# Mamba-2 prefix states: two x tiles per sum, in three fp32r products, with the parts made on VectorE

## Chip, cores and metric

One Trainium2 chip, all 8 cores, one launch. Each core works on its own 128 prompt tokens, one decode token, and the whole prompt in front of its own tokens. The metric is the device time in microseconds of the slowest core; lower is better.

## What is computed

One hybrid decoder layer in fp32. The part that matters here is the chunked Mamba-2 scan: every core needs the state that all earlier tokens leave behind, which it rebuilds from the prompt itself. Cut to that part, the reference is:

```python
xbc = silu(causal_conv(sxbc, buf_s, conv_s_w, conv_s_b))   # width-4 row convolution
xs, bm, cm = split(xbc)                                    # 2048 x, 512 B, 512 C channels
da = dt * a; cs = cumsum(da); seg = cs_l - cs_s
decay = exp(cs_last - cs)
st = einsum('bclgn,bclghp->bcghpn', b, x * dt * decay)     # the state sums
y  = (scores * exp(seg)) @ xdt + (c @ h_prev) * exp(cs)    # the scan of the own tokens
```

Four groups of 8 heads; the prefix has 7 chunks of 128 tokens (`NPC` = 7, `PRE` = 896). Each group has one B tile and four x tiles of 128 channels, so there are 16 x tiles and 4 B tiles.

## The kernel before

The program is one long list of weight tiles. After a head part (memory keys, values, queries) come 80 main steps, s = 0 to 79. In each, TensorE multiplies one tile of own columns (`own_tile`, L1187, 16 fp32 instructions into one of two banks `ob0`, `ob1` in turn) and then a quarter of a prompt row tile (`row_part`, L1205, 18 fp32r products into `xp`). Four steps make one row tile b of `X_TILES`: per group the B tile, then four x tiles, so b = 1 is B, 2 to 5 are x, 6 is B and so on up to b = 20, the last x tile. Then 44 further steps (s = 80 to 123) are own tiles alone, for the output projections.

Every engine walks the same steps in program order, and all hand-overs are semaphores. For a row tile b with first step 4b:

- VectorE, step 4b: `keep_row` (L831) moves `xp` to `x_raw`; ScalarE `begin_conv` (L563) makes the first tap; VectorE `row_taps` (L854, one instruction for each of three taps, L861) the rest; ScalarE `finish_row` (L572) applies SiLU.
- TensorE, end of steps 4b+2 and 4b+3: `turn_prefix` (L1239) transposes the row in two halves of 4 and 3 chunks into `m0`.
- VectorE, steps 4b+3 and 4b+4: `keep_turned` (L864) moves each half to SBUF: a B tile by a copy (L873), an x tile times its decay (L876).
- TensorE, end of step 4b+4: `sum_state` (L1251), 7 fp32 products of 128 columns, one per chunk, each two instructions in the trace (L1255).
- VectorE, step 4b+5: the sum goes from `m0` to `h_t` (L1133), which releases `m0` for the next tile's transposes and counts for the scan (`pe.wait_ge(st_read, ...)`, L1327).

The last tile (b = 20) has its own places: transposes at steps 84 and 85, sum at 86. The scan of group g (`ssd`, L968 on VectorE, L1311 on TensorE) sits at places of its own (`at_ssd`, L155); for the last group these are steps 84 to 92. It has, at VectorE step 86, two instructions of 1024 elements (L994, L998); GpSimd's three products for the decode token (L726 to L729) start when VectorE's L1022 of step 85 is done; TensorE's products of the scan (L1332) follow step 89's tile. The differences of the decays (L989, eight instructions, then two Exp on ScalarE, L673) stand at `at_seg` (L161), for groups 1 to 3 at steps 35, 55 and 75.

VectorE also reads the own tiles out of their banks (`finish`, L768), in the step after the tile. A tile's bank is taken again two steps later, and TensorE waits until it was read (L1372). GpSimd makes `row_lo` in every step (L706). Weights come by DMAs from SyncE, six tiles ahead.

Of the kernel before, what the change touches and what calls it, by code (L numbers as in the profile page):

```python
# [29 lines left out]
P = 128  # L30
# [121 lines left out]
def at_state(b): return at_conv(b) + (4 if b < LAST_X else 6)  # L152
# [8 lines left out]
def at_seg(g):  # L161
    return AT_SAM_VALUES + 2 if g == 0 else at_ssd(g - 1, 3) + 4
# [36 lines left out]

class Steps:  # L200
# [13 lines left out]
def build_program():  # L214
    nc = bass.Bass("TRN2", target_bir_lowering=False)
# [27 lines left out]
    with ExitStack() as ctx:  # L243
# [38 lines left out]
        room = sb("room", [P, 2 * ROW + 2 * PRE])  # L282
# [53 lines left out]
        b_tok, xw = room[:, 2 * ROW:2 * ROW + PRE], room[:, 2 * ROW + PRE:]  # L336
        n_even, n_odd, n_t0 = room[:, 0:ROW], room[:, ROW:2 * ROW], room[:, 2 * ROW:3 * ROW]
        n_t = [n_t0, n_t1[:]]
        rs_own, rs_mem = rs_row[:, PRE:], room[:, 3 * ROW:3 * ROW + NM]
# [45 lines left out]
        turned, xw_kept, st_done, st_read = (sem(n) for n in ("turned", "xw_kept", "st_done", "st_read"))  # L385
        att_scored, att_biased, att_exp, att_normed = (sem(n) for n in ("att_scored", "att_biased", "att_exp", "att_normed"))
# [352 lines left out]
        def _(dve):  # L739
# [114 lines left out]
            def row_taps(b):  # L854

                n = X_TILES[b]
                dve.wait_ge(cv_begun, b)
                for j in range(1, KS):
                    if j > 1:
                        dve.wait_ge(conv_step, 3 * (b - 1) + j - 1)  # L860
                    dve.scalar_tensor_tensor(cv[:, 4:], x_raw[:, 4 - j:ROW - j], pc_of(C_SW, n * KS + KS - 1 - j), cv[:, 4:],  # L861
                                             ALU.mult, ALU.add).then_inc(conv_step, 1)

            def keep_turned(b, half):  # L864
# [4 lines left out]
                if x_tiles_before(b):  # L869
                    dve.wait_ge(st_done, x_tiles_before(b))  # L870
                src = m0[:, 0:(c1 - c0) * P]
                if n >= ZT:
                    dve.tensor_copy(b_tok[:, c0 * P:c1 * P], src).then_inc(xw_kept, 1)  # L873
                else:
                    dve.wait_ge(decay_ready, 2)
                    dve.tensor_tensor(xw[:, c0 * P:c1 * P].rearrange("p (c h d) -> p c h d", h=2, d=HD),  # L876
                                      src.rearrange("p (c h d) -> p c h d", h=2, d=HD),
                                      decay[:, c0:c1, 2 * n:2 * n + 2].unsqueeze(3).to_broadcast([P, c1 - c0, 2, HD]),
                                      ALU.mult).then_inc(xw_kept, 1)

# [169 lines left out]
            for u in range(NT + 1):  # L1050
# [75 lines left out]
                for b in range(1, NX):  # L1126
                    for half in range(2):
                        if s == at_turn(b, half) + 1:
                            keep_turned(b, half)
                    if s == at_state(b) + 1 and X_TILES[b] < ZT:  # L1130
                        n = X_TILES[b]
                        dve.wait_ge(st_done, x_tiles_before(b + 1))
                        dve.tensor_copy(h_t[:, n * P:(n + 1) * P], m0[:, 384:512]).then_inc(st_read, 1)  # L1133
# [8 lines left out]
                for g in range(GROUPS):  # L1142
                    ssd(g, s)
            dve.wait_ge(res_root, 1)
# [8 lines left out]
        def _(pe):  # L1153
# [85 lines left out]
            def turn_prefix(b, half):  # L1239
# [5 lines left out]
                if half == 0 and x_tiles_before(b):  # L1245
                    pe.wait_ge(st_read, x_tiles_before(b))
# [4 lines left out]
            def sum_state(b):  # L1251

                pe.wait_ge(xw_kept, 2 * b)
                for c in range(NPC):
                    mm = pe.matmul(m0[:, 384:512], chunk(b_tok, c), chunk(xw, c), start=c == 0, stop=c == NPC - 1)  # L1255
# [55 lines left out]
            def ssd(g, s):  # L1311
# [12 lines left out]
                if s == at_ssd(g, 2):  # L1324
                    pe.wait_ge(ssd_prep, 4 * (g + 1))
                    pe.wait_ge(ssd_mixed, 2 * (g + 1))
                    pe.wait_ge(st_read, 4 * (g + 1))  # L1327
# [28 lines left out]
            for t in range(NT):  # L1356
# [56 lines left out]
                for b in range(1, NX):  # L1413
                    if s == at_state(b) and X_TILES[b] < ZT:
# [7 lines left out]
            pe.wait_ge(st_read, ZT)  # L1422
# [98 lines left out]
```

## Time and profile before

| | us |
|---|---|
| median of 3 runs | 613.37 (613.17 to 613.8) |
| the profiled execution, slowest core | 613.18 |
| its span on that core (core 1), first to last instruction | 611.3 |
| spans of the eight cores | 608.3 to 611.3 |
| TensorE busy | 600.2 |
| VectorE busy | 333.9 |
| ScalarE busy | 192.7 |
| GpSimd busy | 110.5 |

A busy time is the time in which the engine has at least one instruction under way. Matmuls overlap in the array, so the cost of one in a run of matmuls is the distance between starts, not the duration that its row gives. Times in the rows are microseconds from the start of the span on core 1, unless a row is of another core.

### The profile page before, as it was taken

How to read it: one execution, taken by the hardware profiler on the slowest of the kernel's cores; microseconds unless marked ns; L12 is line 12 of the kernel's file. 1: busy time of each engine (PE TensorE's matmuls, PEld its weight loads, DVE VectorE, ACT ScalarE, POOL GpSimd, SP SyncE). 2: the span in 40 equal slices, each digit the busy share in tenths (PEclk: the TensorE clock that was granted, in tenths of full speed). 3: DMA queues.
4: the chain of work that ended last, by engine and by line, in shares of the span. 5: the costliest groups of instructions: out<-in, count | busy, mean ns of one | idle time of the engine just before them, and what ended most of it. 6: DMA issues, size and time to landing. Idle time of an engine off the chain costs nothing.

```text
span 611.3 us, 12887 instructions; the slowest of 8 cores (608.3 to 611.3 us)
## 1 busy us (share of the span) xinstructions
PE 600.2 (98%) x4622; PEld 584.5 (96%) x4622; DVE 333.9 (55%) x655; ACT 192.7 (32%) x315; POOL 110.5 (18%) x115
## 2 busy tenths in 40 slices
PE   7999999999999999999999999999999999999995
PEld 7997889999999999999999999999999999999995
DVE  3779578474343377466647547564643664654112
ACT  5466632242424242124412112441232252401002
POOL 0000012111111131133214113321311340120001
PEclk8999999999999999999999999999999999999999
DMA  7997665575324334454334445344444543869991
GB/s 230 336 329 237 194 196 212 194 223 183 103 87 164 93 125 130 130 171 138 130 123 130 130 128 164 140 131 129 130 130 128 163 117 105 259 207 305 300 296 72
DMA packets 28733, 105.33 MB, mean 172 GB/s; under 512 B 3936, under 2 KB 5632, under 8 KB 28160
## 3 DMA queue, kind: packets, MB, share of 16 engines
q1 hardware_dynamic: 28528, 103.99, 53.1%
q8 instruction: 38, 0.62, 0.4%
q10 hardware_dynamic: 144, 0.52, 0.4%
q14 instruction: 23, 0.19, 0.1%
HBM read 99.66 MB, written 4.85 MB: 171 GB/s over the span
## 4 chain that ended last, share of the span: by engine, by line
PE 94%; DVE 2%; DMA 1%; issue 1%; ACT 1%; DVEq 0%; SPq 0%; ACTq 0%
PE xp L1219 37%; PE ob L1201 33%; PE xp L1201 5%; PE m L1255 4%; PE m L1248 3%; DMA kv_room<-mem 1%; PE ob L1163 1%; PE xp L1163 1%; PE m L1332 1%; PE ob L1178 1%; PE xp L1166 1%; PE ob L1183 1%; PE ob L1166 1%; PE xp L1235 1%; PE m L1280 1%
## 5 line engine op out<-in xcount | busy, mean ns | idle before, releaser
L1201 PE MATMUL ob<-u_own,raw 128*128 128x129 f32 (+1 forms) x1408 | 172.6, 276 | 0.5 <-DVE own_q L783 0.3
L1201 PEld LDWEIGHTS ob<-u_own,raw 128*128 128x128 f32 x1408 | 165.4, 191 | 4.2 <-issue 4.1
L706 POOL TENSOR_TENSOR row_lo<-raw,row_hi 128x256 fp32r<-128x256 f32 x80 | 72.2, 902 | 376.7 <-ACT row_hi L550 376.5
L1219 PE MATMUL xp<-u_hi,row_hi 128*128 128x344 f32 x480 | 108.4, 334 | 0.0
L1219 PE MATMUL xp<-u_hi,row_lo 128*128 128x344 f32 x480 | 101.6, 320 | 0.0
L1219 PE MATMUL xp<-u_lo,row_hi 128*128 128x344 f32 x480 | 101.6, 320 | 0.0
L861 DVE SCALAR_TENSOR_TENSOR room<-room,par_sb 128x1028 f32<-128x1028 f32 x60 | 83.7, 1395 | 25.5 <-ACT room L570 21.3
L550 ACT ACTIVATE row_hi<-raw 128x256 fp32r<-128x256 f32 x80 | 33.2, 415 | 196.5 <-PE xp L1219 190.2
L1219 PEld LDWEIGHTS xp<-u_lo,row_hi 128*128 128x128 f32 x480 | 80.7, 188 | 0.0
L1219 PEld LDWEIGHTS xp<-u_hi,row_lo 128*128 128x128 f32 x480 | 80.4, 188 | 0.0
L1219 PEld LDWEIGHTS xp<-u_hi,row_hi 128*128 128x128 f32 x480 | 77.2, 189 | 0.0
L844 DVE TENSOR_TENSOR room<-xp,rs_row 128x1032 f32<-128x1032 f32 x21 | 25.9, 1232 | 50.0 <-PE xp L1219 46.2
L876 DVE TENSOR_TENSOR room<-m,decay 128x512 f32<-128x512 f32 (+1 forms) x32 | 20.0, 625 | 48.5 <-PE m L1248 47.3
L1201 PE MATMUL ob<-own,raw 128*128 128x129 f32 x352 | 40.8, 275 | 0.0
L1201 PEld LDWEIGHTS ob<-own,raw 128*128 128x128 f32 x352 | 40.1, 192 | 0.5 <-issue 0.5
L570 ACT ACTIVATE room<-room,par_sb 128x1032 f32<-128x1032 f32 x20 | 25.0, 1250 | 30.9 <-DVE room L850 30.4
L575 ACT ACTIVATE room<-room 128x896 f32<-128x896 f32 x20 | 19.1, 953 | 47.1 <-DVE room L861 47.1
L751 DVE TENSOR_TENSOR kv_lo<-raw,kv_hi 128x1024 fp32r<-128x1024 f32 x16 | 20.4, 1279 | 14.5 <-ACT kv_hi L542 13.6
L1255 PE MATMUL m<-room 128*128 128x128 f32 x224 | 27.6, 275 | 0.0
L1255 PEld LDWEIGHTS m<-room 128*128 128x128 f32 x224 | 26.9, 191 | 0.0
L542 ACT ACTIVATE kv_hi<-raw 128x1024 fp32r<-128x1024 f32 x16 | 17.0, 1060 | 17.4 <-PE ob L1166 6.4
L1248 PE MATMUL m<-consts_sb,room 128*128 128x128 f32 x140 | 21.9, 273 | 0.3 <-issue 0.3
(275 smaller groups left out, 641.0 us busy)
## 6 DMA issues: line engine op xcount, KB each, us to landing
raw<-w_main SPq DMA_DIRECT2D x80, 640.0 KB, 4.2
raw<-w_out SPq DMA_DIRECT2D x44, 512.0 KB, 5.4
raw<-w_head SPq DMA_DIRECT2D x23, 512.0 KB, 9.8
x_row_sb<-x_row SPq DMA_DIRECT2D x4, 896.0 KB, 13.4
kv_room<-cs_rows SPq DMA_DIRECT2D x4, 512.0 KB, 6.1
kv_room<-mem SPq DMA_DIRECT2D x2, 512.0 KB, 8.0
own<-keys SPq DMA_DIRECT2D x1, 1024.0 KB, 6.1
own<-vals SPq DMA_DIRECT2D x1, 1024.0 KB, 7.5
```

Source lines behind the costliest of these rows:

```text
L550: act.activation(row_hi[s % ROW_SLOTS][:], raw[t % RAW_SLOTS][:, KT * P:], ACT.Copy).then_inc(row_high, 1)
L570: act.activation(cv, x_raw, ACT.Identity, scale=pc_of(C_SW, n * KS + KS - 1), bias=pc_of(C_SB, n)).then_inc(cv_begun, 1)
L575: act.activation(cv[:, 4:4 + PRE], cv[:, 4:4 + PRE], ACT.Silu).then_inc(cv_ready, 1)
L706: pool.tensor_tensor(row_lo[r][:], raw[t % RAW_SLOTS][:, KT * P:], row_hi[r][:].bitcast(F32), ALU.subtract).then_inc(row_low, 1)
L751: dve.tensor_tensor(kv_lo[j % KV_SLOTS][:], raw[t % RAW_SLOTS][:, 0:KT * P], kv_hi[j % KV_SLOTS][:].bitcast(F32), ALU.subtract).then_inc(k ...
L844: dve.tensor_tensor(pieces(x_raw), xp[:, :, 0:PIECE], pieces(rs_row), ALU.mult).then_inc(x_kept, 1)
L861: dve.scalar_tensor_tensor(cv[:, 4:], x_raw[:, 4 - j:ROW - j], pc_of(C_SW, n * KS + KS - 1 - j), cv[:, 4:], ALU.mult, ALU.add).then_inc(co ...
L876: dve.tensor_tensor(xw[:, c0 * P:c1 * P].rearrange("p (c h d) -> p c h d", h=2, d=HD), src.rearrange("p (c h d) -> p c h d", h=2, d=HD), d ...
L1201: mm = pe.matmul(bank(t)[:, 0:n], raw[t % RAW_SLOTS][:, k * P:(k + 1) * P], v, start=k == 0 and first_out(t), stop=k == KT - 1 and last_ou ...
L1219: mm = pe.matmul(xp[:, p, 0:PIECE], wt, u[:, k, p * PIECE:(p + 1) * PIECE], start=k == 0 and n == 0, stop=k == KT - 1 and n == 2)
L1248: tr = pe.transpose(chunk(m0, c % 4), chunk(cv[:, 4:], c), ident)
L1255: mm = pe.matmul(m0[:, 384:512], chunk(b_tok, c), chunk(xw, c), start=c == 0, stop=c == NPC - 1)
```

## The change

Two neighbouring x tiles share one sum: their parts lie side by side (256 columns), and B and x are each split into a high fp32r part and the rest, so that one sum is three products (high by high, high by rest, rest by high) of 7 chunks each. For an x tile, VectorE keeps the decayed half in a small `xw` and then makes `x_hi` (a copy) and `x_lo` (a subtraction): for the first half behind the scan's part of step 4b+3, for the second between the first and second row tap of the next tile; for the last tile both halves behind the scan's part of steps 85 and 86. For a B tile both parts are made straight from `m0`. The sum stands at step 4b+5 (4b+4 before), at 88 for the last tile (86 before), and only for odd x tiles. The decay differences of groups 1 to 3 move to steps 38, 58 and 78. Buffers are laid out anew; the room set aside for GpSimd's DMA descriptors shrinks (the kernel issues no DMA there).

```diff
-def at_state(b): return at_conv(b) + (4 if b < LAST_X else 6)
+def at_state(b): return at_conv(b) + (5 if b < LAST_X else 8)
 def at_seg(g):
-    return AT_SAM_VALUES + 2 if g == 0 else at_ssd(g - 1, 3) + 4
+    return AT_SAM_VALUES + 2 if g == 0 else at_ssd(g - 1, 3) + 7
+def pairs_before(b):
+    return x_tiles_before(b) // 2
+def ends_pair(b):
+    return 0 <= X_TILES[b] < ZT and X_TILES[b] % 2 == 1
-    nc = bass.Bass("TRN2", target_bir_lowering=False)
+    nc = bass.Bass("TRN2", target_bir_lowering=False, dynamic_dma_scratch_size=1024)
...
+        b_hi, b_lo = (sb(n, [P, PRE], F32R) for n in ("b_hi", "b_lo"))
+        xw = sb("xw", [P, 4 * P])
+        x_hi, x_lo = (sb(n, [P, NPC, 2, P], F32R) for n in ("x_hi", "x_lo"))
...
             (row_taps, in the loop over the taps j)
+                    if j == 1 and b > 1 and at_turn(b - 1, 1) + 1 == at_conv(b) and X_TILES[b - 1] < ZT:
+                        split_turned(b - 1, 1)
             (keep_turned)
-                if x_tiles_before(b):
-                    dve.wait_ge(st_done, x_tiles_before(b))
                 if n >= ZT:
-                    dve.tensor_copy(b_tok[:, c0 * P:c1 * P], src).then_inc(xw_kept, 1)
+                    if pairs_before(b):
+                        dve.wait_ge(st_done, pairs_before(b))
+                    part = slice(c0 * P, c1 * P)
+                    dve.tensor_copy(b_hi[:, part], src).then_inc(b_high, 1)
+                    dve.wait_ge(b_high, 2 * (n - ZT) + half + 1)
+                    dve.tensor_tensor(b_lo[:, part], src, b_hi[:, part].bitcast(F32), ALU.subtract).then_inc(xw_kept, 1)
                 else:
                     dve.wait_ge(decay_ready, 2)
+                    if x_tiles_before(b) or half:
+                        dve.wait_ge(x_low, 2 * x_tiles_before(b) + half)
...
+            def split_turned(b, half):
+                m = x_tiles_before(b)
+                c0, c1 = (0, 4) if half == 0 else (4, NPC)
+                x = xw[:, 0:(c1 - c0) * P].rearrange("p (c d) -> p c d", d=P)
+                dve.wait_ge(xw_kept, 2 * (b - 1) + half + 1)
+                if pairs_before(b):
+                    dve.wait_ge(st_done, pairs_before(b))
+                dve.tensor_copy(x_hi[:, c0:c1, m % 2, :], x).then_inc(x_high, 1)
+                dve.wait_ge(x_high, 2 * m + half + 1)
+                dve.tensor_tensor(x_lo[:, c0:c1, m % 2, :], x, x_hi[:, c0:c1, m % 2, :].bitcast(F32), ALU.subtract).then_inc(x_low, 1)
             (VectorE's steps)
-                    if s == at_state(b) + 1 and X_TILES[b] < ZT:
+                    if s == at_state(b) + 1 and ends_pair(b):
                         n = X_TILES[b]
-                        dve.wait_ge(st_done, x_tiles_before(b + 1))
-                        dve.tensor_copy(h_t[:, n * P:(n + 1) * P], m0[:, 384:512]).then_inc(st_read, 1)
+                        dve.wait_ge(st_done, pairs_before(b + 1))
+                        dve.tensor_copy(h_t[:, (n - 1) * P:(n + 1) * P], m0[:, 256:512]).then_inc(st_read, 1)
...
                 for g in range(GROUPS):
                     ssd(g, s)
+                for b in range(1, NX):
+                    if X_TILES[b] < ZT and (s == at_turn(b, 0) + 1 or b == LAST_X and s == at_turn(b, 1) + 1):
+                        split_turned(b, s - at_turn(b, 0) - 1)
             (sum_state, on TensorE)
                 pe.wait_ge(xw_kept, 2 * b)
-                for c in range(NPC):
-                    mm = pe.matmul(m0[:, 384:512], chunk(b_tok, c), chunk(xw, c), start=c == 0, stop=c == NPC - 1)
+                pe.wait_ge(x_low, 2 * x_tiles_before(b + 1))
+                for n, (bt, x) in enumerate(((b_hi, x_hi), (b_hi, x_lo), (b_lo, x_hi))):
+                    for c in range(NPC):
+                        mm = pe.matmul(m0[:, 256:512], chunk(bt, c), x[:, c, :, :], start=n == 0 and c == 0, stop=n == 2 and c == NPC - 1)
                 mm.then_inc(st_done, 1)
             (turn_prefix, the scan and the end: counts of pairs in place of tiles)
-                if half == 0 and x_tiles_before(b):
-                    pe.wait_ge(st_read, x_tiles_before(b))
+                if half == 0 and pairs_before(b):
+                    pe.wait_ge(st_read, pairs_before(b))
-                    pe.wait_ge(st_read, 4 * (g + 1))
+                    pe.wait_ge(st_read, 2 * (g + 1))
```

## Rows read from the trace of the kernel before

**Rows 1.** The page: busy time of TensorE, and its granted clock in 40 slices.
```profile
PE   600.2 (98%) x4622; PEld 584.5 (96%) x4622; DVE 333.9 (55%) x655; ACT 192.7 (32%) x315; POOL 110.5 (18%) x115
...
PEclk8999999999999999999999999999999999999999
```
**Rows 2.** The chain that ended last, around step 40 (start, length, what, count).
```profile
306.93 1.56 PE m L1255 x14
308.49 1.82 PE ob L1201 x16
```
**Rows 3.** Timeline of TensorE in the head part: fp32r products of 256 columns.
```profile
26.25 2.08 PE L1163 MATMUL xp<-mem_hl,kv_hi 128*128 128x256 f32 x16
...
29.13 2.08 PE L1163 MATMUL xp<-mem_hl,kv_hi 128*128 128x256 f32 x16
```
**Rows 4.** Single lines of VectorE (count, ns min/median/max), and two of its groups.
```profile
L955 DVE TENSOR_SCALAR kv_room<-kv_room,small x1: 353/353/353, 189.2 to 189.2; 128x256 f32<-128x256 f32 x1
...
L989 DVE TENSOR_SCALAR kv_room<-kv_room,cs_own x32: 276/281/286, 211.3 to 495.0; 128x128 f32<-128x128 f32 x32
...
L1007 DVE TENSOR_TENSOR own<-own,kv_room 128x512 f32<-128x512 f32 x4 | 2.8, 693 | 1.0 <-DVE kv_room L1002 1.0
L873 DVE COPY room<-m 128x512 f32<-128x512 f32 x4 | 2.8, 690 | 9.1 <-PE m L1248 9.1
L873 DVE COPY room<-m 128x384 f32<-128x384 f32 x4 | 2.2, 558 | 0.0
```
**Rows 5.** Timeline of VectorE in step 39: one instruction behind another without a wait.
```profile
297.56 0.69 DVE L876 TENSOR_TENSOR room<-m,decay 128x512 f32<-128x512 f32 x1 [1.72 <-PE m L1248]
298.17 0.95 DVE L1038 RECIPROCAL own_q<-own_q 128x129 f32<-128x129 f32 x1
```
**Rows 6.** Timeline of steps 40 to 42.
```profile
302.12 1.98 PE L1201 MATMUL ob<-u_own,raw 128*128 128x133 f32 x16
302.20 1.23 DVE L844 TENSOR_TENSOR room<-xp,rs_row 128x1032 f32<-128x1032 f32 x1 [1.82 <-PE xp L1219]
...
305.79 4.35 DVE L861 SCALAR_TENSOR_TENSOR room<-room,par_sb 128x1028 f32<-128x1028 f32 x3 [0.93 <-ACT room L570]
...
307.58 1.47 POOL L706 TENSOR_TENSOR row_lo<-raw,row_hi 128x256 fp32r<-128x256 f32 x1 [4.25 <-ACT row_hi L550]
...
310.07 0.28 DVE L794 COPY t_ch<-ob 128x133 f32<-128x133 f32 x1
...
312.97 1.95 PE L1201 MATMUL ob<-u_own,raw 128*128 128x129 f32 x16
```
**Rows 7.** Timeline of steps 80 to 89, where the last row tile meets the scan.
```profile
520.76 4.07 DVE L861 SCALAR_TENSOR_TENSOR room<-room,par_sb 128x1028 f32<-128x1028 f32 x3 [1.28 <-ACT room L570]
...
527.52 0.63 PE L1248 MATMUL m<-consts_sb,room 128*128 128x128 f32 x4 [0.29 <-issue]
...
531.99 1.04 POOL L726 TENSOR_TENSOR sam_late<-sam_late,small 128x512 f32<-128x512 f32 x1 [26.82 <-DVE small L1022]
532.88 1.24 DVE L994 TENSOR_TENSOR kv_room<-kv_room 128x1024 f32<-128x1024 f32 x1
532.99 2.02 POOL L727 TENSOR_TENSOR sam_late<-kv_room,small 128x512 f32<-128x512 f32 x1
534.04 2.06 DVE L998 TENSOR_TENSOR kv_room<-kv_room,own_q 128x1024 f32<-128x1024 f32 x1
540.20 0.44 PE L1332 MATMUL m<-kv_room 128*64 128x128 f32 x4
```
**Rows 8.** Timeline of TensorE on core 7, its clock there, and two spans with clocks.
```profile
10.40 0.36 PE L1163 MATMUL xp<-mem_hl,kv_hi 128*128 128x256 f32 x1 [2.31 <-ACT mem_hl L589]
...
13.00:14.00 1.00, 1.00 (x7) 1.00 (x6) 0.66 (x2) 1.00 (x3) 0.00 (x0) 0.50 1.04 288
...
core 0: 609.2 us, clock 0.998
...
core 7: 610.6 us, clock 0.996
```

More of the change, by code:

```diff
@@ L281, in build_program @@
         kv_room = sb("kv_room", [P, 4096])
-        room = sb("room", [P, 2 * ROW + 2 * PRE])
+        room = sb("room", [P, 2 * ROW])
+        with nc.sbuf_tensor("norm_room", [P, ROW + NM], F32) as norm_room:
+            pass
+        b_hi, b_lo = (sb(n, [P, PRE], F32R) for n in ("b_hi", "b_lo"))
+        xw = sb("xw", [P, 4 * P])
+        x_hi, x_lo = (sb(n, [P, NPC, 2, P], F32R) for n in ("x_hi", "x_lo"))
         rs_row = sb("rs_row", [P, ROW])
@@ L335, in build_program @@
         x_raw, cv = room[:, 0:ROW], room[:, ROW:2 * ROW]
-        b_tok, xw = room[:, 2 * ROW:2 * ROW + PRE], room[:, 2 * ROW + PRE:]
-        n_even, n_odd, n_t0 = room[:, 0:ROW], room[:, ROW:2 * ROW], room[:, 2 * ROW:3 * ROW]
+        n_even, n_odd, n_t0 = room[:, 0:ROW], room[:, ROW:2 * ROW], norm_room[:, 0:ROW]
         n_t = [n_t0, n_t1[:]]
-        rs_own, rs_mem = rs_row[:, PRE:], room[:, 3 * ROW:3 * ROW + NM]
+        rs_own, rs_mem = rs_row[:, PRE:], norm_room[:, ROW:]
         chunk = lambda v, c: v[:, c * P:(c + 1) * P]
@@ L385, in build_program @@
         turned, xw_kept, st_done, st_read = (sem(n) for n in ("turned", "xw_kept", "st_done", "st_read"))
+        b_high, x_high, x_low = (sem(n) for n in ("b_high", "x_high", "x_low"))
         att_scored, att_biased, att_exp, att_normed = (sem(n) for n in ("att_scored", "att_biased", "att_exp", "att_normed"))
@@ L868, in keep_turned @@
                 dve.wait_ge(turned, 2 * (b - 1) + half + 1)
-                if x_tiles_before(b):
-                    dve.wait_ge(st_done, x_tiles_before(b))
                 src = m0[:, 0:(c1 - c0) * P]
                 if n >= ZT:
-                    dve.tensor_copy(b_tok[:, c0 * P:c1 * P], src).then_inc(xw_kept, 1)
+                    if pairs_before(b):
[4 more added lines that the diff above has]
+                    dve.tensor_tensor(b_lo[:, part], src, b_hi[:, part].bitcast(F32), ALU.subtract).then_inc(xw_kept, 1)
                 else:
                     dve.wait_ge(decay_ready, 2)
-                    dve.tensor_tensor(xw[:, c0 * P:c1 * P].rearrange("p (c h d) -> p c h d", h=2, d=HD),
+                    if x_tiles_before(b) or half:
+                        dve.wait_ge(x_low, 2 * x_tiles_before(b) + half)
+                    dve.tensor_tensor(xw[:, 0:(c1 - c0) * P].rearrange("p (c h d) -> p c h d", h=2, d=HD),
                                       src.rearrange("p (c h d) -> p c h d", h=2, d=HD),
@@ L1413, in _ @@
                 for b in range(1, NX):
-                    if s == at_state(b) and X_TILES[b] < ZT:
+                    if s == at_state(b) and ends_pair(b):
                         sum_state(b)
@@ L1421, in _ @@
                     ssd(g, s)
-            pe.wait_ge(st_read, ZT)
+            pe.wait_ge(st_read, ZT // 2)
             pe.wait_ge(res_summing, KT - 2)
```

## The prediction

> **What bounds the kernel now.** I read the page first: TensorE is busy for 98% of the span, at full granted clock in all slices but the first [rows 1]. So an instruction taken from TensorE is worth its time, and work given to VectorE (55% busy) is free until TensorE waits for it. Then the chain that ended last: around step 40 it is TensorE alone, with a state sum starting at 306.93 and the next tile at 308.49, so a sum costs 1.56 us on the path and a tile of 16 instructions 1.8 [rows 2]. Then two timelines, to see how late VectorE is where TensorE needs it: steps 40 to 42 [rows 6] and steps 80 to 89 [rows 7]. Last, the clock by core [rows 8].
>
> **TensorE's products.** Before: 14 instructions for each of 16 x tiles [rows 2]. After: 21 products of 256 columns for each of 8 pairs. The nearest rows have this very shape, fp32r with 256 columns: tiles of 24 products start at 26.25 and 29.13, so 0.12 us each [rows 3]; a pair costs 21 x 0.12 = 2.52 us. No row of fp32r speaks for another price, and I bound it only by a switch of weights at each end, 0 to 0.1 us per pair. Before step 80 there are 14 old sums (21.84 us) and 7 new ones (17.64 us): **-4.2 us**, at least -3.5. The last two tiles are counted below, where they meet the scan.
>
> **VectorE's new instructions.** Per x tile: two copies out of SBUF and two subtractions of SBUF operands, of 512 and 384 elements; per B tile two more subtractions; half as many copies of the sum. A subtraction of 512 is 0.69 us, as L1007; of 384 I take 0.56, as the other forms of that size [rows 4]. No SBUF-to-SBUF copy of this size is in the trace. From above it is bounded by the copies out of PSUM, 0.69 and 0.56. From below: a one-source instruction within SBUF takes 0.281 for 128 elements and 0.353 for 256, or 0.56 ns per element more [rows 4], which gives 0.50 and 0.42. I take these, as source and destination are alike. An instruction that waits for the one before starts about 0.1 after its end (three taps of 1.29 take 4.07 us [rows 7]); one that doesn't wait starts 0.08 before it (0.61 after the start of one of 0.69 [rows 5]).
>
> So the parts of the second half, put behind the first tap, take up the gap between the taps and delay the other two by 0.42 + 0.1 + 0.56 less these overlaps, **0.8 us**. The parts of the first half stand behind the scan in step 4b+3, in place of the decay differences where there were any; in step 39, with the norm one of the fullest, its 1.2 us fall into the 1.82 us in which VectorE idles ahead of `keep_row` [rows 6], at no cost. If that cover were gone, the excess would stall TensorE's next row part one for one, once the slack is used (`keep_row` ends at 303.43, step 40's tile at 303.9). The moved differences and their two Exp stay ahead of GpSimd's and VectorE's use at steps 45 and 46 and so on; SyncE's loads and stores of the scan keep their steps and have no new wait. In step 36, ScalarE is now free for the first tap.
>
> **Where VectorE is late in the main steps.** Behind the taps VectorE reads step 4b's tile out of its bank, and the tile of step 4b+2 waits for that. In step 40 the read ended at 310.35 and the tile started at 312.97 [rows 6]. That slack was mostly the state sum of step 40: without it the tile is due at 311.41. The read moves to 311.15; GpSimd's `row_lo`, which took 1.47 us beside the taps [rows 6], may hold one instruction up by some 0.4 more, and a release takes about 0.25 us to show as a start. Stall 0 to 0.4. Four such steps (32, 40, 52, 72) have no sum behind them: 0 to 1.3 us; I take **+0.3**, the low side, as without the hold-up the read is in time.
>
> **The last tile.** Its second half has no later tile's taps to hide in. On the clock of before: the taps start at 520.76 and end 0.8 later than they did, so the SiLU and the transposes behind it move from 527.52 [rows 7] to 528.3. TensorE, rid of the sum of step 80, is ready 1.6 us earlier and idles some 2.6 us in steps 83 and 84, against 0.29. VectorE's step 85 then ends 0.8 late, followed by copy and subtraction of the first half (1.2), the old copy work and L994 and L998, which ended at 536.1 [rows 7] and now end at 538.1; then the second half's parts, 1.0: both parts are there at 539.1, and TensorE starts the sum at 539.4. It was ready at the end of step 88's tile: 528.3 plus the 12.68 us that it took from 527.52 to 540.20, less a sum and a tile (1.56 + 1.8) = 537.6. The sum (2.52) and step 89's tile (1.8) follow, and the scan's products start at 543.7, not 540.20: +3.5. What adds to it is GpSimd. Beside its L726 to L729, instructions of two SBUF operands take turns: L727 took 2.02 where L726 of the same size took 1.04, and L998 took 2.06 where L994 took 1.24 [rows 7]. The first half's subtraction is issued just as L726 gets its turn: +0.9. **Tail +4.4**; at least +2.7, if L998 is not held up any more (0.8), and up to +4.9 with the dearer copies (0.2 + 0.14 + 0.14). All sums of the last pair are in it.
>
> One rule would make it less. The Trainium skill ("VectorE: DVE Perf Modes", The DRAIN you can't avoid) says that a semaphore behind each of a row of copies costs nothing extra, as the next one waits for the pipe to empty anyway. Here it does cost: 0.1 after the end against 0.08 before it. By the rule the three waiting subtractions would be 0.18 cheaper each, the tail +3.9.
>
> **The clock.** TensorE would be idle for 1.6 us ahead of the transposes and, with 4.4, 2.7 us ahead of the sum. In the head part of this execution, core 7 idled 2.31 us before 10.40 and then stood at a granted 0.50, the 1.2 GHz level, by 13.00; core 0, without such a gap, kept 1.00 and ended 1.4 us earlier [rows 8]. From nothing to 2.8 us (both gaps) is possible; I take **+1.4**, one fall, since the slowest of eight cores sets the time.
>
> **Sum.** 613.18 - 4.2 + 0.3 + 4.4 + 1.4 = 615.1 for this execution; the median is 0.19 above it: **615.3**, 0.3% slower. Its own range is 614.0 to 616.8. After the scan nothing changes: the output tiles follow each other without waits.
>
> **Rivals.** (a) The clock holds: 613.9, no change. For it: gaps this long in mid-load are not in the trace. (b) GpSimd and VectorE don't collide in the tail, so that the stall is 2.7 and too short for the clock: 613.37 - 4.2 + 0.3 + 2.7 = 612.2. (c) Faster: the last tile's parts are ready when step 88's tile ends, 537.6, which decides; VectorE would have to be 1.5 us faster than I count in steps 85 and 86. Then only the late transposes are left: 528.3 + 9.3 + 2.52 + 1.8 = 541.9, +1.7, and no clock falls: 610.9 to 611.2. For it: VectorE has slack everywhere else; against it: every instruction of the two steps has its row. (d) Worse: both gaps drop the clock, copies cost as from PSUM, all four main steps stall: 613.37 - 4.2 + 1.3 + 4.9 + 2.8 = 618.2. That the new products are no cheaper than the old has rows 4 against it.
>
> **Chances.** Forecast 0.36, (a) 0.24, (b) 0.20, (c) 0.16, (d) 0.04. What a measurement can tell from no change is 0.2%, 1.23 us: faster is below 612.14, slower above 614.60. Faster takes (c) and just over half of (b): 0.27. Slower takes the forecast, (d) and the upper end of (a): 0.43. The rest is the same, 0.30. Cases of both signs hold much, so the range runs from (c)'s lower end, 610.9, to the forecast's upper end, 616.7.
>
> **What would show it.** In the profile after: fp32r products of the sums at 0.12 us and no sum in steps 16, 32, 40; TensorE's idle time ahead of the step-88 sum, released by VectorE's last subtraction, near 2.7 us; the scan's products of the last group 0.5 us later than before on the span's clock, or less; a stretch at granted 0.50 near 540. Wrong if the sum at step 88 finds its parts ready, if the taps grow by much more than 0.8, or if TensorE waits for banks all through the main steps.

## The result and the profile after

The changed kernel takes 618.21 us (median of 4 runs, 617.76 to 618.74) against 613.59 (613.17 to 615.33): a ratio of 1.0075, 95% interval 1.0063 to 1.0087. It is slower by three quarters of a per cent, 4.6 us, where 615.3 was forecast; the range ended at 616.7. Some executions, of the kernel before too, had cores at a lower granted clock over long stretches; the ratios leave them out, and experiment 7 has too few others for one.

The page of the profiled execution (618.07 us) has TensorE less busy than before [rows 1], VectorE busier (375.7 us against 333.9), and in the chain that ended last TensorE now has only four fifths, where it had 94% (the last line is of before):

```profile
PE 598.2 (97%) x4566; PEld 581.5 (94%) x4566; DVE 375.7 (61%) x719; ACT 189.6 (31%) x313; POOL 103.6 (17%) x115
...
PE 81%; DVE 9%; issue 5%; ACT 2%; DMA 1%; POOL 1%; DVEq 0%; SPq 0%; ACTq 0%; POOLq 0%
...
PE 94%; DVE 2%; DMA 1%; issue 1%; ACT 1%; DVEq 0%; SPq 0%; ACTq 0%
```

So TensorE lost time to waits. The view of what TensorE waited for names them (slowest core, 6; columns: us in total, times, longest):

```profile
PE m L1292 <- DVE x_lo L911: 2.4, 1, 2.4
PE xp L1254 <- DVE room L857: 2.3, 2, 1.2
...
PE m L1283 <- ACT room L588: 1.6, 1, 1.6
```

L1292 is the new sum, L1254 the row part, L1283 the transposes of the row, L857 the move out of `xp`, L588 the SiLU. The first and the third are the two gaps of the last tile that the prediction has. The second is new: two row parts wait for `keep_row`.

To see what each stretch costs, I took from the timelines the start of row part 0, of row part 79 and of the scan's first product of the last group, on every core. What stands ahead of row part 0 takes 81.8 to 84.8 us before and 81.7 to 84.8 after, and what follows the scan's products about 71 to 72 in both. The two stretches between differ (us, all cores):

| kernel | row part 0 to 79 | row part 79 to the scan's products |
|---|---|---|
| before | 428.5 (one core 428.9) | 26.9 |
| after | 427.3 to 427.7 | 31.4 on three cores, 32.9 on five |
| change | -1.1 | +4.5, and +1.5 more on five cores |

-1.1 + 4.5 + 1.5 = +4.9, as the two profiled executions differ (618.07 - 613.18); the spans of their slowest cores differ by 5.3, as these two cores (1 before, 6 after) differ by 0.3 behind the scan's products too. The forecast had -3.9 + 4.4 + 1.4 = +1.9. So the tail and its clock came as forecast, and 2.8 us were lost in the main steps.

**Where in the main steps.** The distances between neighbouring row parts, before and after, differ in a few steps only, and alike on all cores. In each of the 14 steps that lost a sum it is 1.56 to 1.59 us shorter. In the seven that gained one it is 2.17 to 2.51 longer. The rest of it: +1.32 from step 35 to 36, +1.46 from 55 to 56, +0.52 from 61 to 62, and 0.10 to 0.16 each after steps 33, 41, 53 and 73. The two large ones, 2.8 together, are the steps of the two waits for L857, of which the view above counts 2.3. This is how it looks around step 35, first before (core 1), then after (core 0), in the timelines:

```profile
276.11 0.69 DVE L876 TENSOR_TENSOR room<-m,decay 128x512 f32<-128x512 f32 x1 [3.12 <-PE m L1248]
276.72 0.68 DVE L1027 TENSOR_TENSOR kv_room<-kv_room 128x512 f32<-128x512 f32 x1
...
278.81 1.86 DVE L989 TENSOR_SCALAR kv_room<-kv_room,cs_own 128x128 f32<-128x128 f32 x8
...
280.74 1.23 DVE L844 TENSOR_TENSOR room<-xp,rs_row 128x1032 f32<-128x1032 f32 x1
```

```profile
269.41 0.17 DVE L1054 TENSOR_TENSOR small<-small,own 128x4 f32<-128x4 f32 x1
...
271.35 0.69 DVE L896 TENSOR_TENSOR xw<-m,decay 128x512 f32<-128x512 f32 x1 [1.47 <-PE m L1283]
...
273.19 0.73 POOL L719 TENSOR_TENSOR row_lo<-raw,row_hi 128x256 fp32r<-128x256 f32 x1
273.34 1.14 DVE L1059 TENSOR_TENSOR kv_room<-kv_room 128x512 f32<-128x512 f32 x1 [1.30 <-POOL kv_room L742]
...
275.88 0.43 DVE L909 CAST x_hi<-xw 128x512 fp32r<-128x512 f32 x1
...
276.39 0.73 POOL L719 TENSOR_TENSOR row_lo<-raw,row_hi 128x256 fp32r<-128x256 f32 x1 [2.46 <-ACT row_hi L563]
276.41 1.25 DVE L911 TENSOR_TENSOR x_lo<-xw,x_hi 128x512 fp32r<-128x512 f32 x1
...
277.59 1.22 DVE L857 TENSOR_TENSOR room<-xp,rs_row 128x1032 f32<-128x1032 f32 x1
...
278.95 0.71 PE L1254 MATMUL xp<-u_hi,row_hi 128*128 128x344 f32 x3 [1.08 <-DVE room L857]
```

Read it from below. Row part 36 is ready 1.08 us before `xp` is free. `xp` is late because the copy and the subtraction stand ahead of L857 and take 1.7 us from the start of the one to the start of L857, 0.56 of it because GpSimd's `row_lo` began at 276.39, just ahead of the subtraction: 1.25 us in place of the 0.69 that 13 of the 16 subtractions of this size take. Ahead of them VectorE idles 1.30 us for GpSimd's third decode product (L742), which hangs on VectorE's own L1054 at 269.41, and up to there VectorE has worked since the taps of step 32 (258.58) without a gap of more than 0.17 us. The differences (1.86 us) that stood here are gone, but so is the sum of step 32: TensorE comes 1.56 us sooner, and this chain over VectorE and GpSimd does not.

The same two stretches add up the loss. From the first transposed half (L876, now L896) to the row's move (L844, now L857) VectorE took 4.63 us before (276.11 to 280.74) and takes 6.24 now (271.35 to 277.59). The idle time adds 1.38 (1.30, and 0.08 by which the two instructions had overlapped). L1059 adds 0.46: it takes 1.14 us where L1027 of before took 0.68, as another `row_lo` began just ahead of it at 273.19. The copy and the subtraction, 1.71, take 0.22 less than the differences did with their gap (1.93). Of these 1.6, 0.3 was slack, and row part 36 comes 1.32 later. So the exchange itself was not dearer; the room for it was gone.

Step 75 has the same scan work and the same two instructions and no such wait on most cores: there VectorE only copies own tiles (0.29 us each) in steps 72 to 74, where in 32 to 34 it has a convolution of some 3 us, and `row_lo` starts at 491.88, behind the subtraction, which takes 0.69.

**The tail** (core 0, whose clock held; L1026 and L1030 are L994 and L998 of before [rows 7]):

```profile
517.56 1.29 DVE L874 SCALAR_TENSOR_TENSOR room<-room,par_sb 128x1028 f32<-128x1028 f32 x1 [1.28 <-ACT room L583]
...
519.90 2.67 DVE L874 SCALAR_TENSOR_TENSOR room<-room,par_sb 128x1028 f32<-128x1028 f32 x2
...
525.25 0.63 PE L1283 MATMUL m<-consts_sb,room 128*128 128x128 f32 x4 [1.61 <-ACT room L588]
...
529.73 1.13 POOL L739 TENSOR_TENSOR sam_late<-sam_late,small 128x512 f32<-128x512 f32 x1 [30.33 <-DVE small L1054]
530.06 1.34 DVE L911 TENSOR_TENSOR x_lo<-xw,x_hi 128x512 fp32r<-128x512 f32 x1
...
532.39 1.22 DVE L1026 TENSOR_TENSOR kv_room<-kv_room 128x1024 f32<-128x1024 f32 x1
...
533.52 2.29 DVE L1030 TENSOR_TENSOR kv_room<-kv_room,own_q 128x1024 f32<-128x1024 f32 x1
...
535.73 0.54 DVE L909 CAST x_hi<-xw 128x384 fp32r<-128x384 f32 x1
536.38 0.56 DVE L911 TENSOR_TENSOR x_lo<-xw,x_hi 128x384 fp32r<-128x384 f32 x1
...
537.08 1.07 PE L1292 MATMUL m<-x_hi,b_hi 128*128 128x256 f32 x7 [2.44 <-DVE x_lo L911]
...
537.99 1.00 PE L1292 MATMUL m<-x_lo,b_hi 128*128 128x256 f32 x7
...
538.83 1.00 PE L1292 MATMUL m<-x_hi,b_lo 128*128 128x256 f32 x7
...
541.55 0.44 PE L1369 MATMUL m<-kv_room 128*64 128x128 f32 x4
```

The taps take 5.01 us from first start to last end, 0.94 more than in [rows 7] (0.8 was forecast with a copy of 0.42 in the gap, which takes 0.54 or 0.55); the transposes wait 1.61, the sum 2.44. Seven products start 0.84 us after the seven before: 0.12 each, as in [rows 3]. On core 6 the same sum starts at 539.23, and the clock behind it falls (windows of two us: behind the window and its length stand the busy times of the five engines with their counts, then the granted clock, here 1.00, 0.81, 0.50, 0.83; DMA share and GB/s end the line; 0.50 is the 1.2 GHz level):

```profile
537.00:539.00 2.00, 0.00 (x0) 0.00 (x0) 1.90 (x4) 0.00 (x0) 0.00 (x0) 1.00 1.22 213
539.00:541.00 2.00, 1.77 (x12) 1.80 (x13) 1.48 (x5) 0.00 (x0) 0.00 (x0) 0.81 0.77 309
541.00:543.00 2.00, 2.00 (x11) 2.00 (x10) 1.16 (x5) 0.00 (x0) 0.00 (x0) 0.50 0.41 160
543.00:545.00 2.00, 2.00 (x16) 2.00 (x16) 0.42 (x1) 0.00 (x0) 0.00 (x0) 0.83 0.00 0
```

### The profile page after: what moved, and what is told of

It reads as the page before. It is cut to its first block, busy times and chain, and to the rows that moved or that the text cites. A ratio compares the mean times of both kernels' runs of the same rounds, so it can differ in the third digit from the quotient of the medians.

```text
span 616.5 us, 12929 instructions; the slowest of 8 cores (613.1 to 616.5 us)
## 1 busy us (share of the span) xinstructions
PE 598.2 (97%) x4566; PEld 581.5 (94%) x4566; DVE 375.7 (61%) x719; ACT 189.6 (31%) x313; POOL 103.6 (17%) x115
## 4 chain that ended last, share of the span: by engine, by line
PE 81%; DVE 9%; issue 5%; ACT 2%; DMA 1%; POOL 1%; DVEq 0%; SPq 0%; ACTq 0%; POOLq 0%
PE xp L1254 32%; PE ob L1236 28%; PE xp L1236 4%; PE m L1292 3%; PE m L1283 2%; DVE room L874 2%; DMA kv_room<-mem 1%; PE ob L1198 1%; PE xp L1198 1%; PE m L1369 1%; DVE room L857 1%; PE ob L1213 1%; ACT room L583 1%; PE xp L1201 1%; DVE x_hi L909 1%
## 5 line engine op out<-in xcount | busy, mean ns | idle before, releaser
L719 POOL TENSOR_TENSOR row_lo<-raw,row_hi 128x256 fp32r<-128x256 f32 x80 | 67.8, 847 | 369.7 <-ACT row_hi L563 369.7
L1254 PE MATMUL xp<-u_hi,row_hi 128*128 128x344 f32 x480 | 108.3, 334 | 2.3 <-DVE room L857 2.3
L1254 PE MATMUL xp<-u_lo,row_hi 128*128 128x344 f32 x480 | 101.7, 320 | 0.0
L1254 PE MATMUL xp<-u_hi,row_lo 128*128 128x344 f32 x480 | 101.4, 319 | 0.0
L874 DVE SCALAR_TENSOR_TENSOR room<-room,par_sb 128x1028 f32<-128x1028 f32 x60 | 90.0, 1500 | 14.2 <-ACT room L583 10.9
L1254 PEld LDWEIGHTS xp<-u_lo,row_hi 128*128 128x128 f32 x480 | 80.8, 188 | 0.0
L1254 PEld LDWEIGHTS xp<-u_hi,row_lo 128*128 128x128 f32 x480 | 80.2, 188 | 0.0
L1254 PEld LDWEIGHTS xp<-u_hi,row_hi 128*128 128x128 f32 x480 | 77.1, 189 | 2.7 <-issue 2.6
L896 DVE TENSOR_TENSOR xw<-m,decay 128x512 f32<-128x512 f32 (+1 forms) x32 | 20.0, 625 | 47.4 <-PE m L1283 46.1
L857 DVE TENSOR_TENSOR room<-xp,rs_row 128x1032 f32<-128x1032 f32 x21 | 25.9, 1231 | 35.2 <-PE xp L1254 31.8
L588 ACT ACTIVATE room<-room 128x896 f32<-128x896 f32 x20 | 19.0, 952 | 63.3 <-DVE room L874 63.3
L911 DVE TENSOR_TENSOR x_lo<-xw,x_hi 128x512 fp32r<-128x512 f32 (+1 forms) x32 | 21.7, 678 | 3.3
L1283 PE MATMUL m<-consts_sb,room 128*128 128x128 f32 x140 | 21.9, 273 | 1.6 <-ACT room L588 1.6
L1283 PEld LDWEIGHTS m<-consts_sb,room 128*128 128x128 f32 x140 | 17.6, 141 | 2.4 <-issue 1.8
```

Source lines behind the costliest of these rows:

```text
L588: act.activation(cv[:, 4:4 + PRE], cv[:, 4:4 + PRE], ACT.Silu).then_inc(cv_ready, 1)
L719: pool.tensor_tensor(row_lo[r][:], raw[t % RAW_SLOTS][:, KT * P:], row_hi[r][:].bitcast(F32), ALU.subtract).then_inc(row_low, 1)
L857: dve.tensor_tensor(pieces(x_raw), xp[:, :, 0:PIECE], pieces(rs_row), ALU.mult).then_inc(x_kept, 1)
L896: dve.tensor_tensor(xw[:, 0:(c1 - c0) * P].rearrange("p (c h d) -> p c h d", h=2, d=HD), src.rearrange("p (c h d) -> p c h d", h=2, d=HD), ...
L911: dve.tensor_tensor(x_lo[:, c0:c1, m % 2, :], x, x_hi[:, c0:c1, m % 2, :].bitcast(F32), ALU.subtract).then_inc(x_low, 1)
L1254: mm = pe.matmul(xp[:, p, 0:PIECE], wt, u[:, k, p * PIECE:(p + 1) * PIECE], start=k == 0 and n == 0, stop=k == KT - 1 and n == 2)
```

## The experiments

Each starts from the changed kernel. Times are given by the ratio to the kernel before, measured beside it, with its 95% interval; the two stretches are read as in the table above.

**1. The first half's parts behind `keep_row`, for the two tiles whose row parts waited.**

```diff
                     if s == at_conv(b):
                         keep_row(b)
+                        if b - 1 in (8, 13):
+                            split_turned(b - 1, 0)
...
-                    if X_TILES[b] < ZT and (s == at_turn(b, 0) + 1 or b == LAST_X and s == at_turn(b, 1) + 1):
+                    if X_TILES[b] < ZT and (s == at_turn(b, 0) + 1 and b not in (8, 13) or b == LAST_X and s == at_turn(b, 1) + 1):
```

> For row tiles 8 and 13 alone the first half's copy and subtraction stand behind the next row's move out of xp (step 36 and 56) in place of behind the scan's part (step 35 and 55). Theory A, that these two instructions hold up the next row part: the two waits of 1.1 and 1.2 us on that move are gone, the stretch from row part 0 to row part 79 falls from 427.4 to about 424.9 us, and the time from 618.2 to 615.6. Rival B, that VectorE is behind by then whatever stands there, and the work only moves: the taps of steps 36 and 56 end 1.2 us later, banks are read late, and the stretch stays within 0.5 us of 427.4, the time within 0.5 of 618.2.

The stretch of row parts fell to 424.8 us (424.7 to 425.1), the ratio to 1.0029 (1.0016 to 1.0042): A. The distances of steps 35 and 55 fell by 1.32 and 1.30, and no later one grew. The timeline (core 0) shows why nothing came back later: behind `keep_row` the two instructions stand while ScalarE makes the first tap, and here `row_lo` does not meet them, so that the subtraction takes 0.69 again:

```profile
278.16 1.23 DVE L857 TENSOR_TENSOR room<-xp,rs_row 128x1032 f32<-128x1032 f32 x1
...
279.78 0.72 PE L1256 MATMUL xp<-u_hi,row_hi 128*128 128x344 f32 x3
...
280.20 0.43 DVE L909 CAST x_hi<-xw 128x512 fp32r<-128x512 f32 x1
...
280.73 0.69 DVE L911 TENSOR_TENSOR x_lo<-xw,x_hi 128x512 fp32r<-128x512 f32 x1
```

**2. The decay differences back in their old place.**

```diff
-    return AT_SAM_VALUES + 2 if g == 0 else at_ssd(g - 1, 3) + 7
+    return AT_SAM_VALUES + 2 if g == 0 else at_ssd(g - 1, 3) + 4
```

> The decay differences stand at steps 35, 55 and 75 again. Theory A (VectorE is full there, and only there): the eight differences, 1.86 us, come on top of the waits ahead of row parts 36 and 56, 1.1 to 2.9 us and 1.2 to 3.1, and open one of about 1.5 ahead of row part 76: the stretch of row parts 0 to 79 grows from 427.4 to 432.7 us, the time from 618.2 to 623.5. Rival C, that the differences cost time in their new places (steps 38, 58, 78) and the waits come from the shorter steps of TensorE alone: the time falls or stays within 0.5 us of 618.2.

The ratio is 1.0176 (1.016 to 1.0192), 624.1 us: A, and C is out. On core 0 steps 35 and 36 grew by 1.29 together, 55 and 56 by 1.54, 75 by 1.12 and 41 by 0.32, in all 4.3 of the 5.3 expected, as some of the work that comes later finds slack. Cores 2, 5 and 7 lost another 1.3 in step 36, and 5 and 7 another 1.1 to 1.2 in step 56, behind these longer waits: their granted clock was 0.67 to 0.73 from 280 to 285 us, and 0.66 on 5 and 7 from 390 to 395, where the others kept 1.00. The stretch is 431.6 to 434.3 us. So the move of the differences is a part of the change that pays, some 6 us by the two ratios (1.0176 against 1.0075), about 4.3 of it without the clock; without the move the change would cost more than twice as much.

**3. The last tile's parts ahead of the scan's instructions.**

```diff
                         if s == at_turn(b, half) + 1:
                             keep_turned(b, half)
+                            if b == LAST_X:
+                                split_turned(b, half)
```

(and the call behind the scan left to the other tiles)

> For the last row tile both halves' copy and subtraction stand right behind the multiplication by the decay, ahead of the scan's instructions of steps 85 and 86. If the wait ahead of the last sum comes from the two scan instructions of 1024 elements (1.2 and 2.3 us) that stand ahead of the second half's parts, the parts are there 3.5 us earlier and the 2.4 us wait is gone; if an idle TensorE is also what lowers its clock there, all cores keep a granted 1.00 through 535 to 545. Then the way from row part 79 to the scan's products falls from 31.4 (32.9 on five cores) to 29.0 us on all cores, and the time from 618.2 to 614.3. Rival: the scan's instructions, 1.9 us later, hold up the scan's products in turn, and the time stays above 616.5.

Half of it came: 30.7 us on all cores, the clock held everywhere, a ratio of 1.0048 (1.0032 to 1.0064), 616.2 us. The wait for the parts is gone, and 1.6 of its 2.4 us stand in a new place, ahead of the scan's products (what TensorE waited for, core 0):

```profile
PE m L1285 <- ACT room L588: 1.6, 1, 1.6
PE m L1371 <- DVE h_t L1167: 1.6, 1, 1.6
```

L1167 is the copy of the finished sum. TensorE's next tile, right behind the sum, started at 536.96, but the copy only at 539.97: in VectorE's program it stands in step 89, behind the five instructions of the last group's decode product. What I had overlooked is that an earlier sum helps only if what reads it can come earlier too.

**4. TensorE kept busy in the gap ahead of the last sum,** by transposes whose result nobody reads.

```diff
                 pe.wait_ge(xw_kept, 2 * b)
+                for i in range(20 if b == LAST_X else 0):
+                    pe.transpose(chunk(m0, 0), chunk(cv[:, 4:], i % NPC), ident)
                 pe.wait_ge(x_low, 2 * x_tiles_before(b + 1))
```

> Ahead of the last sum's wait TensorE makes 20 transposes whose result nobody reads (20 x 0.107 = 2.1 us, in the wait of 2.4). If the idle time is what lowers the clock, every core keeps a granted 1.00 from 535 to 545 us, the way from row part 79 to the scan's products is 31.4 to 31.6 us on all cores in place of 31.4 on three and 32.9 on five, and the time falls by 1.5 us to 616.7. If the fall has another cause (the burst of fp32r products, a change of phase on all cores), five cores still show it and the time stays at 618.2 to 618.5.

All eight cores took 31.4 us, none 32.9, and the ratio is 1.0053 (1.0035 to 1.0071), 616.1 us by its median. The granted clock of core 3, one of the five whose clock had fallen, now:

```profile
536.00:539.00 3.00, 2.75 (x25) 2.54 (x24) 2.48 (x6) 0.00 (x0) 0.00 (x0) 1.00 0.92 195
539.00:542.00 3.00, 3.00 (x29) 3.00 (x28) 2.07 (x7) 0.00 (x0) 0.00 (x0) 1.00 0.57 227
```

The parts came no sooner; only the idle time ahead of the sum was filled. So the idle time is the cause of the fall, and its price, 1.5 us, is close to the forecast's term.

One core of this run also shows, by chance, what the meeting with `row_lo` costs in step 35. On core 3 `row_lo` began 0.01 us behind the subtraction:

```profile
277.77 0.69 DVE L911 TENSOR_TENSOR x_lo<-xw,x_hi 128x512 fp32r<-128x512 f32 x1
277.78 1.28 POOL L719 TENSOR_TENSOR row_lo<-raw,row_hi 128x256 fp32r<-128x256 f32 x1 [2.49 <-ACT row_hi L563]
```

There the distance of the step is 0.59 us shorter than on the seven others, where `row_lo` began first and the subtraction took 1.24 to 1.26.

**5. The first half's parts ahead of the scan's part, for the same two tiles as in 1.** VectorE idles there for GpSimd anyway (1.30 us in step 35).

```diff
                         if s == at_turn(b, half) + 1:
                             keep_turned(b, half)
+                            if half == 0 and b in (8, 13):
+                                split_turned(b, 0)
```

(and the call behind the scan left to the other tiles)

> For row tiles 8 and 13 alone the first half's copy and subtraction stand ahead of the scan's part of steps 35 and 55 in place of behind it, in the 1.3 and 1.7 us in which VectorE waits there for GpSimd's third product. Theory A (the place decides): they take up idle time, the row part is not held up any more, and the stretch of row parts 0 to 79 falls from 427.4 to 424.9 us, the time to about 615.7. Rival D (instructions of VectorE and GpSimd with two SBUF operands take turns, so the time is only handed on): the subtraction and GpSimd's second and third product hold each other up, the third product ends 0.6 to 1.2 us later, and half or more of the 1.1 and 1.2 us waits stays: a stretch of 426 to 427.3, a time of 616.8 to 618.

D: the stretch is 426.7 us (426.6 to 426.8), inside its range, and the ratio 1.0046 (1.0028 to 1.0064), some 616.2 us by it, 0.6 below D's lowest time. The distances of steps 35 and 55 fell by 0.53 and 0.16 only, 0.7 of the 2.6 that experiment 1 gave. The timeline (core 0):

```profile
270.91 1.27 POOL L742 TENSOR_TENSOR kv_room<-kv_room 128x512 f32<-128x512 f32 x1
271.16 1.30 DVE L909 CAST x_hi<-xw 128x512 fp32r<-128x512 f32 x1 [0.17 <-DVE xw L896]
...
272.14 0.92 POOL L719 TENSOR_TENSOR row_lo<-raw,row_hi 128x256 fp32r<-128x256 f32 x1
...
272.56 1.04 DVE L911 TENSOR_TENSOR x_lo<-xw,x_hi 128x512 fp32r<-128x512 f32 x1
```

The idle 1.3 us were not free: the copy takes 1.30 us in place of 0.43, until L742 ends, and the subtraction 1.04 in place of 0.69, beside `row_lo`. VectorE idles there because GpSimd is at work, and while GpSimd is at work these two are held up.

**6. Both moves together (1 and 3), and the decode product of the last group behind the copy.**

```diff
-    ... else (4, 6, 9, 10, 4, 12, 8))[stage]
+    ... else (4, 6, 9, 10, 4, 12, 9))[stage]
```

> The two moves that took away the waits of the main steps and of the tail together, and the scan's decode products of the last group (five VectorE instructions) one step later, behind the copy of the last sum. Theory: the stretch of row parts is 424.8 us (427.4 after the change, 428.5 before), and TensorE waits neither for the parts nor for the copy, which cost it 1.6 us where the parts alone were moved: the way from row part 79 to the scan's products is 30.7 - 1.6 = 29.1 us (26.9 before), the granted clock stays at 1.00. Sum against the kernel before: -3.7 + 2.2 = -1.5 us, a ratio of 0.9975. Rival: the copy waits for something else in its place, and the ratio is 0.999 to 1.001.

424.8 and 29.1 us, and a ratio of 0.9972 (0.9962 to 0.9983): as expected, and the first version that beats the kernel before. What is left of the tail is the wait of 1.6 us ahead of the last transposes. The next four go after it.

**7 to 9. The last tile's steps later,** each from number 6. Number 7 puts the transposes at steps 85 and 86. Number 8 moves with them what TensorE and VectorE do for the scan at 84 and 85. Number 9 moves the sum and the rest of the scan too.

```diff
-def at_turn(b, half): return at_conv(b) + ((2, 3) if b < LAST_X else (4, 5))[half]
+def at_turn(b, half): return at_conv(b) + ((2, 3) if b < LAST_X else (5, 6))[half]
...
-    ... else (4, 6, 9, 10, 4, 12, 9))[stage]
+    ... else (5, 6, 9, 10, 5, 12, 9))[stage]
...
-def at_state(b): return at_conv(b) + (5 if b < LAST_X else 8)
+def at_state(b): return at_conv(b) + (5 if b < LAST_X else 9)
-    ... else (5, 6, 9, 10, 5, 12, 9))[stage]
+    ... else (5, 6, 10, 11, 5, 13, 10))[stage]
```

(the first pair is number 7, with the second it is number 8, with all number 9)

> As the kernel with both moves, and the last row tile's transposes one step later (steps 85 and 86). If the 1.6 us that TensorE waits for the last row's SiLU are what is left of the tail, an own tile (1.8 us) fills them: the way from row part 79 to the scan's products is 27.3 to 27.6 us in place of 29.1, and the time is -3.7 + 0.5 = -3.2 us against the kernel before, a ratio of 0.9948. Rival: the second half, one step later, makes the parts late for the sum at step 88, and 0.5 to 1.5 of it come back: a ratio of 0.996 to 0.998.

> As the kernel with both moves, and at steps 84 and 85 the last row's transposes and what TensorE and VectorE do there for the last group's scan stand one step later, with the second half's parts still ahead of the two scan instructions of 1024 elements. The sum stays at step 88. The 1.6 us wait ahead of the transposes is filled by an own tile; VectorE has the parts 8.2 us after the transposes, at about 533.3 on the clock of the kernel with both moves, where TensorE is due at 532.5: a wait of 0.8 to 1.0 takes its place. Against that kernel -0.7 us: a ratio to the kernel before of about 0.996. If the wait is over 2 us again, it stays at 0.997 or above.

> As the one before, and the last sum and all that follows in the scan one step later too (steps 89 to 98). Theory: an own tile (1.8 us) stands in every wait of the tail, TensorE waits nowhere between steps 82 and 90, no clock falls there, and the time is the kernel with both moves less 1.6: a ratio of about 0.9945. What the scan gives is used from step 100 on, so that a step later costs nothing. Rival: the output tiles of the scan then wait for its norm, and the 1.6 us come back there: 0.997.

All three missed. In 7 TensorE waits 1.8 us at step 84 all the same, as the scan's own transposes need ScalarE's next instruction (L591), and 3.3 us for the parts, since the second half now stands behind the scan's long instructions again: 32.7 us, and 34.2 on the cores whose clock fell. Of number 7 only these stretches up to the scan are read. Number 8 has a ratio of 1.0031 (1.002 to 1.0041) and 9 of 1.0026 (1.0016 to 1.0036), both slower than number 6. In 8 the way to the scan's products is 31.7 us on the three cores that kept their clock, and 32.6 to 33.9 on the five whose clock fell behind the wait; in 9 it fell on seven. In both TensorE went on to the own tile of step 85, and that wait is longer (number 8, core 2):

```profile
524.21 2.02 PE L1240 MATMUL ob<-own,raw 128*128 128x129 f32 x16 [3.29 <-ACT own L625]
```

L625 reads an earlier own tile out of the bank that this one takes, and in ScalarE's program it stands behind the SiLU and a load of its table (1.28 us). So the wait is ScalarE's, whichever instruction of TensorE comes to it first, and an own tile cannot fill it.

**10. As 6, and nothing cut into the last row's taps:** the parts of the tile before it stand behind the third tap.

```diff
-                    if j == 1 and b > 1 and ...
+                    if j == (1 if b < LAST_X else KS - 1) and b > 1 and ...
```

> As the kernel with both moves, and before the last row's taps nothing is cut in: the parts of the tile before it stand behind the third tap in place of between the first and the second. If the parts in the gap delay the taps by the 0.8 us of the prediction, and the 1.6 us that TensorE waits for ScalarE ahead of the last transposes follow the taps one for one, that wait falls to 0.8, the way from row part 79 to the scan's products from 29.1 to 28.3 us, and the ratio to the kernel before from 0.9972 to 0.9959. If the wait is set by ScalarE's own work (the loads of its tables, 1.3 us each) it stays at 1.6 and the ratio at 0.997.

The wait falls to 0.7, the way to 28.2 us on all cores, the three taps take 4.08 us in place of 5.00, and the ratio is 0.9963 (0.9949 to 0.9977), 611.1 us by its median (core 0):

```profile
515.42 4.08 DVE L874 SCALAR_TENSOR_TENSOR room<-room,par_sb 128x1028 f32<-128x1028 f32 x3 [1.28 <-ACT room L583]
...
522.18 0.63 PE L1287 MATMUL m<-consts_sb,room 128*128 128x128 f32 x4 [0.68 <-ACT room L588]
```

By the way to the scan's products it is 0.9 us ahead of number 6 (28.2 against 29.1); the intervals of the two ratios overlap, so that the times alone do not show it. The wait follows the taps one for one, so it is the delay of the taps, and not only ScalarE's own work, that sets it.

## Why the prediction was right in its direction and wrong in its size

**TensorE's products: right.** A sum of a pair takes 2.50 us where nothing else changed in its step (2.52 forecast from [rows 3]), the pitch is 0.12, and the old sums gave back 1.56 to 1.57 each. 14 x 1.565 - 7 x 2.50 = 4.4 us (forecast 4.2). Another 0.5 went in steps 37 and 57, where TensorE had waited a little before. (That the rival of products no cheaper than the old ones "has rows 4 against it" should read [rows 3].)

**"At no cost": wrong, and this is the step that failed.** The prediction put the first half's parts "behind the scan in step 4b+3, in place of the decay differences where there were any", looked at step 39, and took them as hidden. Step 39 did hide them. Steps 35 and 55 did not: 1.32 + 1.46 = 2.8 us, nearly all of the 3.0 between the forecast's +1.9 and the +4.9. Setting 1.2 us in against 1.86 out, "in place of the decay differences", looked safe, but three things were left out. [Rows 6] show 1.82 us of idle time ahead of `keep_row` in step 40; the row of step 36 has none, L844 starting where the differences end. The sum taken out of step 32 brings TensorE's row part 1.56 us nearer, and the chain over VectorE's work of steps 32 to 34 and GpSimd's three products does not come nearer with it (this is read from the timelines; no run puts that sum back). And GpSimd's `row_lo` met the subtraction (0.59 by core 3 of experiment 4) and L1059 (0.46). Experiment 1 took the waits away with one move, and experiment 2 shows that more work in these steps is paid for almost in full. The prediction itself named the price ("the excess would stall TensorE's next row part one for one"), and didn't apply it to the right step.

**Waits for banks in the main steps: small, and one missed.** Four were named, and came with 0.10 to 0.16 each, 0.5 us in all for a forecast of 0.3. A fifth, 0.5, came at step 62, behind step 60, which also lost a sum and wasn't on the list. With these the main steps add up: -4.4 - 0.5 + 1.0 + 2.8 = -1.1.

**The tail: right.** +4.5 against +4.4. The taps were delayed by 0.94 (0.8 forecast), the transposes waited 1.61 more (of "some 2.6" in all with the smaller waits of steps 81 and 83, 0.41 and 0.29), the sum waited 2.44 (2.7), and GpSimd's share was 0.65 on the subtraction and 0.23 on the second long instruction: 0.9 in all as forecast, though the forecast had all of it on the subtraction, so that this agreement is in part luck. By the prediction's estimate from the rule of the Trainium skill ("VectorE: DVE Perf Modes", The DRAIN you can't avoid) the tail was to be 3.9; all 32 subtractions that wait for their copy start 0.10 us after its end, so the row's price held.

**The clock: right, its size in part by luck.** One fall, behind the gap ahead of the sum, cost +1.5 on five cores against +1.4, and experiment 4 shows the cause. But the 1.4 of [rows 8] was the difference of two whole spans: by the starts of row part 0 (82.7 us on core 0, 83.7 on core 7) only 1.0 of it lies in the head part, and 0.4 lies behind the scan's products.

**The number of rival (d), 618.2, is a coincidence.** Of its parts, the waits for banks came near (1.0 of its 1.3) and so did the copy of 384 (0.54 of 0.56). The copy of 512 took 0.43, not 0.69, the clock fell once and not in both gaps, and the waits of row parts, 2.8 us, are not among its parts. (The upper end of the forecast is 616.8 in its sum and 616.7 in its last line; the measured time is above both.)

## What to carry to other kernels

Before an instruction is moved to "idle" time on another engine, look at every step in which it will stand, not at the one that looks fullest, and read there how long before the next reader the engine is done; time taken from the bound engine shortens that slack in the same steps. Idle time of VectorE that waits for GpSimd was no room here for copies and subtractions within SBUF, as the two held each other up (experiment 5). A wait that is filled (experiment 4) or whose cause is moved (3, 10) shows what it was worth; one whose reader is moved (8, 9) passes to the next reader.

## What the runs showed of the hardware that I had not expected

The smaller copy is the slower one. Sixteen of 512 elements within SBUF take 0.42 to 0.43 us, sixteen of 384 0.54 to 0.55 (groups of VectorE's instructions of the changed kernel, core 0; count, then busy us and mean ns):

```profile
L909 DVE CAST x_hi<-xw 128x384 fp32r<-128x384 f32 x16 | 8.7, 545 | 0.0
...
L909 DVE CAST x_hi<-xw 128x512 fp32r<-128x512 f32 x16 | 6.8, 425 | 1.0 <-DVE xw L896 0.9
```

I had estimated 0.50 and 0.42; for the two together that is 0.92 against 0.97, so the errors nearly cancelled. The target has a gap behind every 128 elements, so that it is four chunks for 512 and three for 384, and the source has none. The Trainium skill ("VectorE: DVE Perf Modes", Mode 2×_2P) gives a one-source instruction within SBUF two elements per cycle where the outermost dimension is even (or odd and the same in source and target), and says that this mode takes both read ports. With the source as one run, the two times agree; no run here changes the layout alone.

What GpSimd does to the two agrees as well. In experiment 5 the copy of 512 was held to 1.30 us beside L742. The copies of 384 took 0.54 to 0.55 in all 16 cases of the changed kernel, four of them beside an instruction of GpSimd. The subtraction of 512 took 1.25, 1.03 and 1.34 us where `row_lo` or a decode product had begun ahead of it, and 0.69 in the other 13 cases. In these three it ended 0.54 us behind GpSimd's instruction, and the copy of experiment 5 ended 0.28 behind L742. The Trainium skill ("SBUF — State Buffer", Who interferes with whom) counts among VectorE's instructions that contend with GpSimd those in such a mode and those with two inputs in SBUF, where GpSimd reads SBUF too, and says of the mode that whichever starts first has the shared ports for its whole instruction. These numbers agree, but for some 0.15 us of VectorE's own time in each that ran beside GpSimd's (0.69 - 0.54, 0.43 - 0.28).

All eight cores had the same idle time ahead of the last sum, 2.4 us, and only five lost the clock; with the same gap (2.3 to 2.5) it was five in experiment 1, eight in 2 and four in 5. So the gap alone doesn't tell which core will lose it; as the slowest of eight sets the time, the fall is best counted in.
